# Expert outputs weighted in the expert step and added onto the residual rows by gathers

### Which function is being tuned?

```
def hier_moe(x, ...):
    # group softmax -> best of 4 groups; expert softmax in it -> top 2 of 4, weights comb
    y = jnp.zeros((n, d), jnp.float32)
    for e in range(N_EXPERTS):                     # 16 experts, hidden width 512
        hdn = jax.nn.silu(xf @ w_gate[e]) * (xf @ w_up[e])
        y = y + comb[:, e:e + 1] * (hdn @ w_down[e])
    return y
h = h + hier_moe(rms_norm(h, ffn_norm), ...)
return rms_norm(h, final_norm)[:, N_META:]
```

### What was edited?

- The routing code also splits the pair weights into three bf16 parts and names them by expert (`named_w`); eight small matmuls in the first expert's step turn them into a weight for every slot (`slot_w`), and GpSimd copies out each expert's column (`weigh`). The hidden product `mid` is multiplied by it, so that stored rows are weighted already.
- Once expert 13 is stored, GpSimd issues eight gathers with `compute_op=ADD` from `slot_rows` straight into `h`, two for each tile of tokens, the second of a tile after the first has landed; rows that belong to expert 14 or later are pointed at a row of zeros. After expert 14's store four more add its rows.
- The tail's matmuls with the identity and the two weighted sums of each tile become one addition of PSUM and `h`.
- The meta matmuls of the first group stand ahead of its keys, and the first scores of each group wait for them.
- The table of slots holds the pair's weight beside its token; the overflow branch uses it.

```diff
@@ -82,11 +82,10 @@
     outs = []
     for g in range(4):
-        meta = [(g, "vm", 0)]
-        outs += [(g, "v", 0), (g, "v", 1)] + meta * (g > 0)
+        outs += [(g, "v", 0), (g, "v", 1), (g, "vm", 0)]
         outs += [(g, "k", i) for i in range(4)]
-        outs += [(g, "q", 0), (g, "q", 1)] + meta * (g == 0)
+        outs += [(g, "q", 0), (g, "q", 1)]
     return outs
...
@@ -329,7 +328,23 @@
         over_i = sb("over_i", [1, OVERFLOW + 1], I32)
         over_pad = sb("over_pad", [P, 1])
-        over_tokens = sb("over_tokens", [P, 1], I32)
+        over_pairs = sb("over_pairs", [P, 2], I32)
+
+        behind_route = named[:, :, :, :, :].rearrange("p a c t n -> p (a c t n)")
+        w_parts = behind_route[:, 0:6 * TT].rearrange("p (i w) -> p i w", w=3)
+        small = behind_route.bitcast(F32)
+        slot_w = small[:, 12:12 + EXPERTS]
+        step_w = small[:, 28:30]
+        slot_f = small[:, 32:32 + 2 * TT].rearrange("p (c t) -> p c t", c=2)
+        pair_info = small[:, 40:40 + 4 * TT].bitcast(I32).rearrange("p (c t o) -> p c t o", c=2, t=TT)
+        early_rows = small[:, 56:56 + 2 * TT].bitcast(I32).rearrange("p (c t) -> p c t", c=2)
+        late_rows = small[:, 64:64 + TT].bitcast(I32)
+        over_rows = small[:, 72:72 + 2 * TT].bitcast(I32).rearrange("p (c t) -> p c t", c=2)
+        in_range, offset = [small[:, at:at + 2 * TT].rearrange("p (c t) -> p c t", c=2) for at in (80, 88)]
+        late_sum = small[:, 96:96 + TT]
+        split_left = small[:, 104:104 + 2 * TT]
+        named_w = pool_buf[:, 2 * D + 5 * TT * EXPERTS:2 * D + 8 * TT * EXPERTS].bitcast(BF16).rearrange(
+            "p (i w n) -> p i w n", i=2 * TT, w=3)
         S = psum("S", [P, 2, 1024])
...
@@ -779,7 +794,10 @@
             pool.wait_ge(consts, CONSTS)
-            pool.dma_start(token_of_slot.rearrange("(p c) o -> p (c o)", p=P), zero_i[:, :]).then_inc(st_zero, 16)
+            pairs_flat = pair_of_slot.rearrange("s o -> (s o)")
+            for half in range(2):
+                pool.dma_start(pairs_flat[SLOTS * half:SLOTS * half + SLOTS].rearrange("(p c) -> p c", p=P),
+                               zero_i[:, :]).then_inc(st_zero, 16)
             def load_bias(head):
...
@@ -858,26 +876,73 @@
             gather(tile_tokens[:, 2:3], xg[0], gathered[0])
-            pool.wait_ge(st_zero, 16)
+            def weigh(e):
+
+                if e >= 2:
+                    pool.wait_ge(mid_ok, e - 1)
+                pool.tensor_copy(step_w[:, e % 2:e % 2 + 1], slot_w[:, e:e + 1]).then_inc(step_w_ok, 1)
+
+            pool.wait_ge(slot_w_ok, 1)
+            weigh(0)
+            weigh(1)
+
+            pool.wait_ge(st_zero, 32)
             pool.wait_ge(slots_ok, 1)
             for c in range(2):
                 for t in range(TT):
-                    pool.indirect_dma_start(token_of_slot, bass.IndirectOffsetOnAxis(ap=slot_id[:, c, t:t + 1], axis=0),
-                                            token_id[:, t:t + 1], None, bounds_check=SLOTS - 1).then_inc(st_table, 16)
+                    pool.indirect_dma_start(pair_of_slot, bass.IndirectOffsetOnAxis(ap=slot_id[:, c, t:t + 1], axis=0),
+                                            pair_info[:, c, t, :], None, bounds_check=SLOTS - 1).then_inc(st_table, 16)
+
+            zero_row = float((EXPERTS - 1) * P)
+            indexed = [0]
+
+            def index_link(ins):
+                indexed[0] += 1
+                ins.then_inc(row_index, 1)
+                pool.wait_ge(row_index, indexed[0])
+
+            def row_numbers(dst, source):
+                index_link(pool.tensor_tensor(offset, offset, in_range, ALU.mult))
+                if source is late_sum:
+                    index_link(pool.tensor_tensor(late_sum, offset[:, 0, :], offset[:, 1, :], ALU.add))
+                index_link(pool.tensor_scalar(dst, source, zero_row, None, ALU.add))
+
+            index_link(pool.tensor_scalar(in_range, slot_f, zero_row - P, None, ALU.is_lt))
+            index_link(pool.tensor_scalar(offset, slot_f, zero_row, None, ALU.subtract))
+            row_numbers(early_rows, offset)
+            index_link(pool.tensor_scalar(in_range, slot_f, zero_row - 0.5, None, ALU.is_gt))
+            index_link(pool.tensor_scalar(offset, slot_f, zero_row, None, ALU.subtract))
+            row_numbers(over_rows, offset)
+            index_link(pool.tensor_scalar(in_range, slot_f, zero_row - P - 0.5, None, ALU.is_gt))
+            index_link(pool.tensor_scalar(offset, slot_f, zero_row, None, ALU.subtract))
+            index_link(pool.tensor_scalar(offset, offset, 0.0, None, ALU.min))
+            row_numbers(late_rows, late_sum)
+
+            def add_pairs(t, rows_of, done):
+
+                pool.indirect_dma_start(h[:, t, :], None, slot_rows, bass.IndirectOffsetOnAxis(ap=rows_of, axis=0),
+                                        bounds_check=SLOTS - 1, compute_op=ALU.add).then_inc(done, 16)
             for s in range(1, EXPERTS):
...
                     pool.wait_ge(xgt_ps, 2 * (s + 1))
                     gather(tile_tokens[:, s + 2:s + 3], xg[s % 2], gathered[s % 2])
+                if s + 1 < EXPERTS:
+                    weigh(s + 1)
                 if s == EXPERTS - 1:
...
                     pool.dma_start(gain[:, :], final_norm.rearrange("(a d) -> a d", a=1).to_broadcast(
                         [P, D])).then_inc(ld_gain_next, 16)
+                    pool.wait_ge(st_y[0], 16 * (EXPERTS // 2 - 1))
+                    pool.wait_ge(st_y[1], 16 * (EXPERTS // 2 - 1))
+                    for c in range(2):
+                        for t in range(TT):
+                            pool.wait_ge(pairs_in[t], 16 * c) if c else None
+                            add_pairs(t, early_rows[:, c, t:t + 1], pairs_in[t])
                 store_y(s - 1, (s - 1) % 2, s)
             pool.wait_ge(st_y[0], 16 * (EXPERTS // 2))
-            pool.wait_ge(st_y[1], 16 * (EXPERTS // 2 - 1))
...
@@ -901,15 +966,17 @@
                         pool.nop()
                     pool.nop()
+                for c in range(2):
+                    for t in range(TT):
+                        pool.wait_ge(pairs_in[t], 32)
+                        add_pairs(t, over_rows[:, c, t:t + 1], over_in)
+                    pool.wait_ge(over_in, 16 * TT * (c + 1))
                 pool.nop()
-
-            pool.wait_ge(piece_lo, 2 * step_piece(EXPERTS, 2))
+            pool.sem_inc(all_over, 1)
             for t in range(TT):
-                for c in range(2):
-                    pool.indirect_dma_start(pair_rows(c, t), None, slot_rows,
-                                            bass.IndirectOffsetOnAxis(ap=slot_id[:, c, t:t + 1], axis=0),
-                                            bounds_check=SLOTS - 1).then_inc(pair_in[2 * t + c], 16)
+                pool.wait_ge(pairs_in[t], 32)
+                add_pairs(t, late_rows[:, t:t + 1], pairs_in[t])
             pool.wait_ge(ld_gain_next, 32)
@@ -1040,7 +1107,7 @@
                     if s == STEPS_OF[kind] - 1:
                         empty(o)
-                        if g > 0 and (kind, i) == ("k", 0):
+                        if (kind, i) == ("k", 0):
                             move_meta(g)
                 elif ev[0] in ("split_sb", "mturn"):
...
@@ -1430,7 +1496,7 @@
                     if s == STEPS_OF[OUTS[o][1]] - 1:
                         empty(o)
-                        if OUTS[o][0] > 0 and OUTS[o][1:] == ("k", 3):
+                        if OUTS[o][1:] == ("k", 3):
                             add_meta(OUTS[o][0])
                 elif ev[0] in ("split_sb", "mturn"):
...
@@ -1564,6 +1628,18 @@
                                    ALU.mult))
+            for c in range(2):
+                dve.tensor_copy(pair_info[:, c, :, 0], token_id[:, :])
+            dve.tensor_copy(pair_info[:, :, :, 1].bitcast(F32), pair_w[:, :, :])
+            of_pair = pair_w[:, :, :].rearrange("p c t -> p (c t)")
+            for part in range(3):
+                rest_of = of_pair if part == 0 else split_left
+                link(dve.tensor_copy(w_parts[:, :, part], rest_of))
+                if part < 2:
+                    link(dve.tensor_tensor(split_left, rest_of, w_parts[:, :, part], ALU.subtract))
+            parts = [P, 2 * TT, 3, EXPERTS]
+            dve.tensor_tensor(named_w, pair.rearrange("p c t n -> p (c t) n").unsqueeze(2).to_broadcast(parts),
+                              w_parts[:, :, :].unsqueeze(3).to_broadcast(parts), ALU.mult).then_inc(named_w_ok, 1)
             count, extra, upto = over_f[:, 0, 0, :], over_f[:, 1, 0, :], over_f[:, 2, 0, :]
             link(dve.tensor_copy(count, PO[:, TT * EXPERTS:(TT + 1) * EXPERTS]))
@@ -1584,6 +1660,7 @@
                 link(dve.tensor_reduce(rt[:, 19, :, c:c + 1], rt[:, 18, :, :], AX.X, ALU.add))
             link(dve.tensor_copy(slot_id[:, 0, :].unsqueeze(2), rt[:, 19, :, 0:1]))
+            dve.tensor_copy(slot_f, rt[:, 19, :, 0:2].rearrange("p t c -> p c t"))
```

(77 more changed lines are left out.)

### What did one profiled run look like?

One profiled execution on the slowest core, in us unless ns is written; L12 is line 12 of the kernel. 1 busy time (PEld: TensorE's weight loads), 2 busy tenths in 40 slices (PEclk: granted clock), 3 DMA queues, 4 the chain that ended last, 5 costly groups with the idle time before them and its releaser, 6 DMA issues.

```text
span 636.1 us, 10697 instructions
## 1 busy us (share of the span) xinstructions
PE 610.6 (96%) x3620; PEld 500.6 (79%) x3620; DVE 457.5 (72%) x647; ACT 420.2 (66%) x752; POOL 103.6 (16%) x157
## 2 busy tenths in 40 slices
PE   8899899999999999999899999999999999999994
PEld 7798697878778877788797888888888888888751
DVE  5442456335544557656878999999999999999957
ACT  6823345554576565556437888888888888888735
POOL 5310323221200000000152110011111111000044
PEclk9999899999999999999999999999999999999998
DMA  8924591023004232019579999999999999999247
GB/s 303 250 87 144 190 330 40 1 91 112 2 2 148 72 116 68 1 67 395 202 219 265 397 400 398 397 399 400 400 400 399 396 395 398 400 400 405 100 156 273
DMA packets 67957, 152.95 MB, mean 240 GB/s; under 512 B 3828, under 2 KB 16348, under 8 KB 67920
## 3 DMA queue, kind: packets, MB, share of 16 engines
q1 hardware_dynamic: 58544, 121.71, 53.0%
q0 software_dynamic: 8976, 30.54, 13.1%
q10 hardware_dynamic: 400, 0.20, 0.1%
HBM read 135.96 MB, written 17.62 MB: 241 GB/s over the span
## 4 chain that ended last, share of the span: by engine, by line
PE 87%; DVE 6%; ACT 3%; DMA 2%; issue 2%; SPq 0%; POOL 0%; DVEq 0%; ACTq 0%
PE S L1732 13%; PE S L1734 13%; PE S L1733 13%; PE PJ L1732 9%; PE PJ L1734 8%; PE PJ L1733 8%; PE S L1875 3%; PE PJ L2046 2%; PE S L2177 2%; PE PO L1917 2%; PE TX L1897 2%; PE PO L1921 2%; PE S L1797 1%; DMA h<-in_x_dram 1%; DMA rows<-rows 1%
## 5 line engine op out<-in xcount | busy, mean ns | idle before, releaser
L1732 PE MATMUL S<-w_hi,act_hi 128*128 128x512 f32 x384 | 152.6, 397 | 2.5 <-DVE act_lo L1616 1.1
L1734 PE MATMUL S<-w_hi,act_lo 128*128 128x512 f32 x384 | 150.0, 391 | 0.0
L1733 PE MATMUL S<-w_lo,act_hi 128*128 128x512 f32 x384 | 149.6, 390 | 0.0
L1638 DVE TENSOR_TENSOR w_lo<-raw,w_hi 128x1024 fp32r<-128x1024 f32 x90 | 108.8, 1224 | 7.3 <-ACT w_hi L1201 3.0
L1201 ACT ACTIVATE w_hi<-raw 128x1024 fp32r<-128x1024 f32 x90 | 95.4, 1060 | 19.1 <-PE S L1734 19.1
L1732 PEld LDWEIGHTS S<-w_hi,act_hi 128*128 128x128 f32 x384 | 72.2, 188 | 17.2 <-issue 2.0
L1734 PEld LDWEIGHTS S<-w_hi,act_lo 128*128 128x128 f32 x384 | 72.1, 188 | 15.3
L1733 PEld LDWEIGHTS S<-w_lo,act_hi 128*128 128x128 f32 x384 | 72.3, 188 | 13.9
L1287 DVE TENSOR_TENSOR w_lo<-raw,w_hi 128x1024 fp32r<-128x1024 f32 x40 | 52.5, 1331 | 24.2 <-ACT w_hi L946 23.9
L1732 PE MATMUL PJ<-w_hi,act_hi 128*128 128x256 f32 (+1 forms) x192 | 66.6, 347 | 0.3
L1732 PE MATMUL PJ<-act_hi,w_hi 128*128 128x264 f32 (+1 forms) x192 | 66.6, 347 | 0.0
(11 more groups left out here) (276 smaller groups left out, 1085.7 us busy)
## 6 DMA issues: line engine op xcount, KB each, us to landing
raw<-in_w_down_dram SPq DMA_DIRECT2D x31, 1024.0 KB, 14.4
attn_buf<-in_w_gate_dram SPq DMA_DIRECT2D x16, 1024.0 KB, 14.7
raw<-in_w_in_dram SPq DMA_DIRECT2D x11, 1024.0 KB, 11.3
raw<-in_w_gate_dram SPq DMA_DIRECT2D x9, 1024.0 KB, 13.1
raw<-in_w_up_dram SPq DMA_DIRECT2D x9, 1024.0 KB, 12.9
attn_buf<-in_w_up_dram SPq DMA_DIRECT2D x8, 1024.0 KB, 14.4
v_buf<-in_w_up_dram SPq DMA_DIRECT2D x8, 1024.0 KB, 13.9
slot_rows<-rows POOLq DMA_DIRECT2D x15, 512.0 KB, 7.1
```

The costliest lines, as they stand in the source:

```text
L1638: dve.tensor_tensor(w_lo[:, b, :], raw_half(m, half), w_hi[:, b, :].bitcast(F32), ALU.subtract).then_inc(piece_lo, 1)
L1732: pe.matmul(dst, lh, rh, start=start, stop=False)
L1733: pe.matmul(dst, lh, rl, start=False, stop=False)
L1734: return pe.matmul(dst, ll, rh, start=False, stop=stop)
```

### How fast was the old version?

| | |
|---|---|
| median of 3 runs | 638.86 us (638.42 to 639.66) |
| the profiled execution's own time | 637.67 us |
| its span | 636.1 us |
| mean granted TensorE clock | 0.987 |
| busy, share of the span | TensorE 96%, VectorE 72%, ScalarE 66%, GpSimd 16% |
| chain that ended last | TensorE 87%, VectorE 6%, ScalarE 3%, DMA 2%, issue 2% |

### Faster or slower?

The edit cost 1.5% of the run time.

The changed kernel takes 648.2 us (median of 4 runs, 646.73 to 649.72) against 638.66 us for the kernel before (now of 4 runs), a ratio of 1.0146 with a 95% interval of [1.0123, 1.0168]: slower by 9.5 us. Its profiled execution took 648.82 us with a span of 647.1 us.

A forecast was written before the change was run, and what follows sets the result against it. TensorE was taken to set the pace from the experts' start to their end, then the tail's gathers, sums and norm. On 638.66 us, -2.0 + 2.6 + 2.8 = +3.4 us gave 642.0 us, range 631.5 to 646.5.

The forecast's parts named there:

- The first group's meta matmuls, taken as -2.0 us: First group: meta values are ready ahead of the first mix, which removes a wait of 2.0 us: -2.0 us.
- The routing, taken as +2.6 us: Routing and first expert: matmuls 0.6 us, reduction 0.2, half split 1.2, longer routing chain 0.6: +2.6 us, not won back.
- An addition priced at 2.6 us: Tail: an adding gather costs between 1.3 us, if reading the residual row is free, and 2.6, held likelier.
- The tail, taken as +2.8 us: After the experts: last addition lands at 631.6 us, then PSUM addition 1.3 and 6.0 us to the end at 638.9: +2.8.
- The first two terms: First group's meta matmuls at -2.0 us and routing at +2.6 us.
- The saved identity matmuls and weighted sums: Tail: the TensorE and VectorE work that the change saves is hidden, with no term of its own in the sum.
- The way to the other side: Tail: additions run at the plain rate, end while the last expert computes; tail ends near 628, time about 631.5 us.
- The chance of 0.40 for faster: Whole kernel: chance 0.40 that the change makes it faster by over 0.2%.

The follow-up runs named there:

- the sums as before: Changed kernel with only its adding gathers undone (eight plain gathers, identity matmuls and two VectorE additions per tile return; row weighting and meta move stay): 634.74 us, ratio 0.9938.

### Why was the prediction wrong?

It forecast 642.0 us, 3.4 us slower, with a range to 646.5; 648.2 us was measured, 9.5 us slower. The direction held, and so did the mechanism, additions and a store that queue on the DMA engines past the experts' end; the size of the term for the tail did not.

The main cause of the loss is that twelve adding gathers replaced eight plain ones on the path that sets the end. With the adding gathers undone and all the rest of the change kept, the kernel took 634.74 us instead of 648.2. Each addition holds the DMA engines for 2.8 us where a plain gather of the same 512 KB takes about 1.5: they moved 183 to 185 GB/s with the engines full against 341 GB/s at a share of 0.95. The window in which they were to hide, from expert 13's store landing (592.9 us) to expert 14's rows being ready (604.4 us), is 11.5 us, and eight additions are 22.

Step by step:

- **The first group's meta matmuls, taken as -2.0 us.** The wait of 2.0 us ahead of the first group's mix went, but the lead at the routing was 4.0 us. Before, the granted clock was 0.57 of full in the 4 us after that wait, so mostly at 1.2 GHz instead of 2.4. In the changed kernel it is 1.00, as this window of its trace shows (us; busy time of TensorE, its loads, VectorE, ScalarE, GpSimd; clock; DMA share; GB/s):

```profile
66.00:70.00 4.00, 4.00 (x33) 3.29 (x32) 1.04 (x2) 1.43 (x4) 1.18 (x2) 1.00 0.35 141
```

  Moved alone, the meta matmuls gave 633.06 us against 639.37 us, and 3.8 us between the profiled spans, 3.5 of them at the routing. The term left out what a wait costs behind its end.
- **The routing, taken as +2.6 us.** The path held: VectorE's splits stood behind a reduction that waited for TensorE. From the routing's `chosen_x` to the last expert's last matmul it measured 2.1 us. The 0.6 us for a longer routing chain weren't there, as the experts' first matmul started 13.0 us after `chosen_x` before and 13.1 after. With the reduction moved behind the splits, in the kernel with the sums as before, 1.7 us came back in the trace; the times moved by 0.7 us (ratios) or 1.4 (medians), with overlapping intervals.
- **An addition priced at 2.6 us, because its destination is read too.** The doubling held, and its base was low: 2.6 is twice the 1.3 us at which GpSimd issues plain gathers, while the DMA engines take 1.5 for one (359 GB/s), and 2.8 for an addition. The Trainium skill, "Collectives: The Full Stack", section "The bandwidth ceiling: the fold count and why AG ≠ RS ≠ AR", puts the adding phase of a collective's ring at half the rate of its copying phase, as the addition reads both operands. By the traces here, for a gather from HBM into SBUF, the factor is 1.95, which agrees; that the second read is what makes it was not tried.
- **The tail, taken as +2.8 us. This is the step that failed; it was +12.9 us.** Counted from the last expert matmul's start (612.9 before, 611.0 after), the prediction has expert 14's store land 4.9 us later, the late additions begin at 6.8 and the last one land at 18.7. Measured were 10.9, 13.2 and 27.8. The first gap: from the first addition's issue to the store's landing it was 28.0 us (593.82 to 621.87) and not 23.3. Each of the eight additions took 2.8 instead of 2.6 us, which is 1.6 of it, and most of the rest is a pipeline that first had to fill, as the first bytes moved 3.0 us after the issue. The store, behind an eighth addition that waited for the fourth to land, was issued only at 612.46 us, 8 us after its rows were ready; but the additions ahead of it kept the DMA engines full (a share of 0.93 to 1.09 in every 2 us from 598 to 620 us), and the prediction had it land behind all eight too. And of the 2 us by which all came earlier, the early additions had 0.7, as they waited for expert 13's store to land. The second gap is the branch for overflow tiles, 2.3 instead of 1.9 us, and the late additions, 14.6 us rather than 11.9: 2.8 us each, and again an empty pipeline to fill, as the DMA engines were idle from about 621 to 626.5 us. VectorE's timeline in the changed kernel shows the late landings one by one:

```profile
630.55 1.23 DVE L1801 TENSOR_TENSOR h<-S,h 128x1024 f32<-128x1024 f32 x1 [18.49 <-DMA h<-slot_rows,named]
633.01 1.22 DVE L1801 TENSOR_TENSOR h<-S,h 128x1024 f32<-128x1024 f32 x1 [1.23 <-DMA h<-slot_rows,named]
636.35 1.22 DVE L1801 TENSOR_TENSOR h<-S,h 128x1024 f32<-128x1024 f32 x1 [2.12 <-DMA h<-slot_rows,named]
638.82 1.22 DVE L1801 TENSOR_TENSOR h<-S,h 128x1024 f32<-128x1024 f32 x1 [1.24 <-DMA h<-slot_rows,named]
```

  Each waited for its tile's addition, 2.5 to 3.3 us after the one before. The last 1.0 us lies behind the last sum: 7.1 us to the end instead of 6.0. The first two terms erred by 2.5 us the other way, so that the sum missed by 7.6 us in the spans and 6.2 in the medians: that is luck, and hides part of the tail's 10.1.
- **The saved identity matmuls and weighted sums are hidden.** This held: TensorE had the last expert's shares for the first two tiles of tokens done by 616 us and then waited 16 us, VectorE 18.5. What was left out is that TensorE's clock falls meanwhile, which costs once the transfers are shorter (next paragraph).

How much of the tail was order shows in the run with expert 14's store issued between the first and the second four additions: 642.80 us, 5.4 less, with no idle stretch of the DMA engines. How much was the addition shows with plain gathers in the same places: 639.42 us, 8.8 less; with both it was 636.23 us. None reached the 634.74 us of eight plain gathers behind the last store, though the intervals of the last two just overlap. The change needs four transfers more, so that expert 14's rows can come last, but with both edits those weren't the limit: the last gather left at 616.96 us, and of eight plain ones at 618.05. There TensorE, without the identity matmuls, had stood idle for 4.1 us, and its last eight matmuls took 6.65 us at a granted clock of 0.60, where the first eight had taken 3.67.

The way to the other side, additions that run at the plain rate and give 631.5 us, would not have been there either: with plain gathers, where the addition is left out, the kernel took 639.42 us, and its tail 28.0 us from the last expert's last matmul against 23.2 before. The chance of 0.40 for faster rested on a tail that the plain rate alone did not give.

### What carries over to other kernels?

Before transfers are moved into an idle stretch, multiply: their number, times the rate of just this kind of transfer, against the stretch's length, and count the one that the next producer needs behind them in the same queue and in the issuing engine's program order. An adding gather saves VectorE and TensorE work, and costs the DMA engines about two plain gathers; that pays only where the engines saved are the ones that the end waits for. And a short wait on TensorE is to be priced with the clock behind it: 2.0 us of wait were worth 3.8. The same holds for work that is taken from TensorE in a tail: what is saved there can come back as a lower clock for the matmuls that stay.

### What did the runs show of the hardware?

- GpSimd takes longer to issue an adding gather than a plain one. Adding gathers took 1.55 to 2.37 us of it, 1.59 in the median, plain ones in the same places 1.00 to 2.04, 1.03 in the median. The plain ones took 1.0 us in the tail, where VectorE waits, and up to 2.0 in the last expert's step, where it is busy; what made them longer wasn't tried. From issue to landing (least, median, greatest) it was 6.3, 8.6 and 10.9 us for the adding gathers of the changed kernel, 4.7, 5.8 and 6.9 for plain ones in their places, and 4.4, 6.2 and 6.4 for the eight plain ones of the kernel before.
- The same gather of expert rows took GpSimd 1.2 us in the kernel before and 3.5 after (median), with VectorE equally busy (96 and 97% of its time from 360 to 460 us). Lines of the profile: ns on GpSimd (least, median, greatest), then the first and last start:

```profile
L842 POOL DMA_INDIRECT pool_buf<-normed_rows,tile_tokens x16: 1002/1204/1212, 317.5 to 556.7; - x16
```

```profile
L860 POOL DMA_INDIRECT pool_buf<-normed_rows,tile_tokens x16: 1002/3489/3502, 313.5 to 554.8; - x16
```

  With the meta matmuls' move alone it stayed at 1.2, and with the sums as before it was 3.5: it comes with the weighting of the rows and not with the additions. It is off the critical path here, and what in the weighting makes it grow wasn't tried.
- Expert 14's store of 512 KB landed 2.9 us after its issue into idle DMA engines, 7.0 behind plain gathers and 9.4 behind adding ones, all on GpSimd's queue. Other traffic delays it as well: 7.1 us is the median of the 15 expert stores, before and after, and most of them fall where the engines are full and move some 400 GB/s.
- TensorE's granted clock was lower behind its waits: 0.57 of full from 66 to 70 us behind a wait of 2.0 us, and 0.60 from 619 to 626 us behind 4.1 us of idling.
